# Squares of the decay on ScalarE, and other places and steps for splits, transposes and compressed scores

**Profile.** One profiled execution on the slowest core, in us unless ns is written; L12 is line 12 of the kernel. 1 busy time (PEld: TensorE's weight loads), 2 busy tenths in 40 slices (PEclk: granted clock), 3 DMA queues, 4 the chain that ended last, 5 costly groups with the idle time before them and its releaser, 6 DMA issues.

```text
span 3196.6 us, 41132 instructions
## 1 busy us (share of the span) xinstructions
PE 3018.4 (94%) x16349; PEld 2571.3 (80%) x16349; DVE 1659.3 (52%) x2849; ACT 1178.3 (37%) x2056; POOL 286.5 (9%) x274
## 2 busy tenths in 40 slices
PE   7999999887889999999888999999999999999999
PEld 5788888765778888887677888888888889888887
DVE  7767666668676666641445744222222655343333
ACT  4632223435673322331444643211112545442222
POOL 2410001001562000010000110000000100010001
PEclk9999999998999999999998999999999999899999
DMA  4235444242003444421000101111111210022231
GB/s 141 95 111 171 149 161 145 86 147 79 1 1 106 145 162 155 158 80 43 9 19 26 32 33 58 64 62 64 62 66 61 62 32 1 27 86 98 88 104 67
DMA packets 76286, 260.19 MB, mean 81 GB/s; under 512 B 8256, under 2 KB 12864, under 8 KB 75968
## 3 DMA queue, kind: packets, MB, share of 16 engines
q1 hardware_dynamic: 76096, 257.57, 24.1%
HBM read 255.44 MB, written 2.10 MB: 81 GB/s over the span
## 4 chain that ended last, share of the span: by engine, by line
PE 49%; DVE 3%; ACT 3%; issue 2%; DVEq 0%; ACTq 0%
PE PS L517 47%; PE PS L1416 2%; DVE SM L2450 0%; PE PS L1450 0%; ACT TMP L1423 0%; DVE PS L2250 0%; DVE SM L2120 0%; ACT TMP L1407 0%; ACT WH L439 0%; DVE QRS L1905 0%; DVE NKL L2174 0%; ACT PB L1423 0%; ACT PB L1407 0%; ACT N L2159 0%; DVE WL L445 0%
## 5 line engine op out<-in xcount | busy, mean ns | idle before, releaser
L439 ACT ACTIVATE WH<-RAW 128x1024 fp32r<-128x1024 f32 (+1 forms) x367 | 379.5, 1037 | 843.9 <-PE PS L517 557.6
L517 PE MATMUL PS<-UH,WH 128*128 128x512 f32 (+1 forms) x1664 | 602.4, 362 | 33.0 <-DVE UL L971 12.7
L445 DVE TENSOR_TENSOR WL<-RAW,WH 128x1024 fp32r<-128x1024 f32 (+1 forms) x367 | 446.4, 1220 | 340.2 <-ACT WH L439 329.3
L517 PE MATMUL PS<-UL,WH 128*128 128x512 f32 (+1 forms) x1664 | 590.7, 355 | 0.0
L517 PE MATMUL PS<-UH,WL 128*128 128x512 f32 (+1 forms) x1664 | 588.0, 353 | 0.0
L517 PEld LDWEIGHTS PS<-UH,WH 128*128 128x128 f32 x1664 | 317.6, 191 | 89.0 <-issue 16.3
L517 PEld LDWEIGHTS PS<-UL,WH 128*128 128x128 f32 x1664 | 317.5, 191 | 47.6 <-issue 5.9
L517 PEld LDWEIGHTS PS<-UH,WL 128*128 128x128 f32 x1664 | 316.4, 190 | 45.2
L658 POOL TENSOR_TENSOR ACC<-ACC,TMP 128x256 f32<-128x256 f32 (+1 forms) x108 | 117.6, 1104 | 2091.5 <-ACT TMP L648 2090.1
L517 PE MATMUL PS<-XSH,WH 128*128 128x512 f32 (+1 forms) x752 | 284.2, 378 | 5.2 <-ACT TMP L815 2.5
L517 PE MATMUL PS<-XSL,WH 128*128 128x512 f32 (+1 forms) x752 | 283.1, 376 | 0.0
(11 more groups left out here) (350 smaller groups left out, 5383.7 us busy)
## 6 DMA issues: line engine op xcount, KB each, us to landing
RAW<-in_mod_w SPq DMA_DIRECT2D x96, 512.0 KB, 3.3
RAW<-in_f_in SPq DMA_DIRECT2D x88, 512.0 KB, 3.4
RAW<-in_g_in SPq DMA_DIRECT2D x88, 512.0 KB, 3.2
RAW<-in_f_out SPq DMA_DIRECT2D x32, 448.0 KB, 3.8
RAW<-in_g_out SPq DMA_DIRECT2D x32, 448.0 KB, 3.1
RAW<-in_a_in SPq DMA_DIRECT2D x16, 512.0 KB, 3.9
RAW<-in_f_out SPq DMA_DIRECT2D x16, 512.0 KB, 4.0
RAW<-in_g_out SPq DMA_DIRECT2D x16, 512.0 KB, 3.2
```

The source lines that it names most:

```text
L439: act.e.activation(hi, raw, ACT.Copy).then_inc(wh.step(n, i), 1)
L445: dve.e.tensor_tensor(lo, raw, hi.bitcast(F32), ALU.subtract).then_inc(wl.step(n, i), 1)
L517: return pe.e.matmul(out, l, r, start=start, stop=stop)
```

**Timings so far.**

| what | us |
|---|---|
| median of three runs | 3192.96 |
| profiled execution: own time / span | 3198.71 / 3196.6 |
| TensorE busy in the span | 3018.4 (94%) |
| VectorE / ScalarE / GpSimd busy | 1659.3 / 1178.3 / 286.5 |

**Reference program.**

```python
def rg_lru(x, gate_w, gate_b, lam):            # recurrent layer of the first block
    ...
    log_a = -LRU_C * jax.nn.softplus(-lam.astype(jnp.float32)) * r
    a = jnp.exp(log_a)
    bterm = jnp.sqrt(-jnp.expm1(2.0 * log_a)) * (i * xf)
    ...
    _, h = lax.associative_scan(combine, (a, bterm), axis=1)

def nsa_single(args):                           # sparse attention of the first block
    ...
    s = jnp.einsum('tghd,cgd->tghc', qt, k_cmp).astype(jnp.float32) * scale
    p_cmp = masked_softmax(s, (cmp_last[None, :] <= t[:, None])[:, None, None, :])
    o_cmp = jnp.einsum('tghc,cgd->tghd', p_cmp.astype(v_cmp.dtype), v_cmp)
    ...

def mla_heads(...):                             # latent attention of the second block
    sc = jnp.einsum('bqhc,bkc->bhqk', q_lat, c_kv) + jnp.einsum('bqhr,bkr->bhqk', q_rope, k_rope)
    p = jax.nn.softmax(sc.astype(jnp.float32) * scale, axis=-1).astype(c_kv.dtype)
    ...

def swa_heads(...):                             # sliding-window attention of the second block
    # softmax over a sink, 256 context keys and a band of the 512 keys, 16 heads, 4 query blocks
    ...
    return o_lat @ w_out, ...
```

**Change tried.** In the recurrent layer the squares go from GpSimd to ScalarE, right behind the exp, and the decays are spread over four tiles of `a_in` (two each) instead of three (3, 3, 2). In the sparse attention the compressed scores take the place of `aux` that the first output does not take, and their products are issued in two parts, at the ends of steps `s + 3` and `s + 2` instead of all at `s + 2`. In the latent attention three slab splits go to other steps, VectorE's one step behind ScalarE's. In the sliding-window attention the transposes of a finished block come two steps later, from a buffer with two places instead of one.

```diff
-        "score": [("lin", 0), ("lin", 1)], "across": [("lin", 2)], "half": [("half", 0), ("half", 1)]},
+        "score": [("lin", 0), ("lin", 1)], "across": [("lin", 2)], "half": [("half", 0), ("half", 1)], "compressed": [("aux", 0)]},
...
     def decays_at(m):
-        return ((0, 1, 2), (3, 4, 5), (6, 7))[m] if m < 3 else ()
+        return (2 * m, 2 * m + 1) if m < 4 else ()
...
             act.e.activation(r, r, ACT.Exp, scale=NSP[:, m:m + 1]).then_inc(act_a.step("decay", m), 1)
+            act.wait_ge(act_a.after("decay", m), pool_a.after(m))
+            act.e.activation(SG[:, m, :], r, ACT.Square).then_inc(act_a.step("square", m), 1)
...
-            dve.wait_ge(act_a.after("tanh", m), pool_a.after("square", m))
+            dve.wait_ge(act_a.after("tanh", m), act_a.after("square", m))
...
-            for k in decays_at(m):
-                pool.wait_ge(act_a.after("decay", k), pool_a.after(k))
-                pool.e.tensor_tensor(SG[:, k, :], RG[:, k, :], RG[:, k, :], ALU.mult).then_inc(pool_a.step("square", k), 1)
...
-        nsa_compressed(pe, 0)
+        psum.rings["compressed"] = [psum.rings["aux"][(psum.turn["aux"] + 1) % 2]]
+        nsa_compressed(pe, 0, (0, 1, 2, 3))
...
+            if s + 3 in CMP[1:]:
+                nsa_compressed(pe, s + 3, (0, 1))
             if s + 2 in CMP[1:]:
-                nsa_compressed(pe, s + 2)
+                nsa_compressed(pe, s + 2, (2, 3))
...
-    def nsa_compressed(pe, n):
+    def nsa_compressed(pe, n, blocks):
...
-        o = psum.enter("half", "compressed", g)
-        pe.wait_ge(*psum.clear("compressed", g), act_q.after("kp", 1), dve_q.after("nsa", 2 * g + 1, 1, "lo"))
...
-        for q in range(4):
+        if blocks[0] == 0:
+            o = psum.enter("compressed", "compressed", g)
+            pe.wait_ge(*psum.clear("compressed", g), act_q.after("kp", 1), dve_q.after("nsa", 2 * g + 1, 1, "lo"))
...
+        for q in blocks:
...
-    AHEAD_AT = {9: 2, 20: 1, 31: 0}
+    AHEAD_AT = {5: 2, 17: 1, 29: 0}
...
-            if s in AHEAD_AT:
-                low(dve, "mla_w", 0, AHEAD_AT[s])
+            if s - 1 in AHEAD_AT:
+                low(dve, "mla_w", 0, AHEAD_AT[s - 1])
...
-            n = s - 4
+            n = s - 6
             if 0 <= n < len(SWA) and SWA[n][1] == 15:
-                flip_tensor(pe, ("swa", SWA[n][0]), OST2, 8, [fin.after("swa", n)])
+                flip_tensor(pe, ("swa", SWA[n][0]), OST2[:, SWA[n][0] % 2, :], 8, [fin.after("swa", n)])
```

More of the change, by code:

```diff
@@ L336, in body @@
     Q3 = at("Q3", V0 + 16 * KB, [128, 4, 16, 128], F32R)
-    OST2 = at("OST2", U0 + 44 * KB, [128, 1024])
+    OST2 = at("OST2", U0, [128, 2, 1024])
     PB2 = at("PB2", U0 + 32 * KB, [128, 4, 768])
@@ L1542, in nsa_tensor @@
                 nsa_transposes(pe, s - 3)
+            if s + 3 in CMP[1:]:
+                nsa_compressed(pe, s + 3, (0, 1))
             if s + 2 in CMP[1:]:
-                nsa_compressed(pe, s + 2)
-    def nsa_compressed(pe, n):
+                nsa_compressed(pe, s + 2, (2, 3))
+    def nsa_compressed(pe, n, blocks):
         g = NW[n].g
-        o = psum.enter("half", "compressed", g)
-        pe.wait_ge(*psum.clear("compressed", g), act_q.after("kp", 1), dve_q.after("nsa", 2 * g + 1, 1, "lo"))
-        mm(pe, o[:, 0:512].rearrange("p (t n) -> p t n", t=4), IDR[:, :], CMR[:, :].unsqueeze(1).to_broadcast([128, 4, 128]), True, False)
-        for q in range(4):
+        if blocks[0] == 0:
+            o = psum.enter("compressed", "compressed", g)
+            pe.wait_ge(*psum.clear("compressed", g), act_q.after("kp", 1), dve_q.after("nsa", 2 * g + 1, 1, "lo"))
+            mm(pe, o[:, 0:512].rearrange("p (t n) -> p t n", t=4), IDR[:, :], CMR[:, :].unsqueeze(1).to_broadcast([128, 4, 128]), True, False)
+        o = psum.at["compressed", g]
+        for q in blocks:
             c, x = slice(96 + 128 * g - 32 * q, 224 + 128 * g - 32 * q), Q2[:, q, 4 * g:4 * g + 4, :]
@@ L1555, in nsa_compressed @@
             last = mm(pe, o[:, 0:512], KPL[:, c], x, False, q == 3)
-        last.then_inc(score.step("compressed", g), 1)
+        last.then_inc(score.step("compressed", g, blocks[-1]), 1)
     def nsa_scores(pe, n):
@@ L1664, in compressed_scalar @@
     def compressed_scalar(act, g):
-        act.wait_ge(score.after("compressed", g), *([score.after("nsa", CMP[g - 1])] if g else []))
+        act.wait_ge(score.after("compressed", g, 3), *([score.after("nsa", CMP[g - 1])] if g else []))
         act.e.activation(CS[:, :], psum.at["compressed", g][:, 0:512], ACT.Copy).then_inc(act_q.step("compressed", g), 1)
@@ L2402, in swa_tensor @@
     def swa_tensor(pe):
-        for s in range(len(SWA) + 5):
+        for s in range(len(SWA) + 6):
             if s < len(SWA):
@@ L2444, in swa_vector @@
     def swa_vector(dve):
-        for s in range(len(SWA) + 4):
+        for s in range(len(SWA) + 6):
             n = s - 1
@@ L2459, in swa_vector @@
                 q, h = SWA[n]
-                dve.wait_ge(outp.after("swa", n), recip.after("swa", n), *([flip.after(("swa", q - 1), 4)] if q else []))
-                dve.e.tensor_scalar(OST2[:, 64 * h:64 * h + 64], psum.at["outp", "swa", n][:, 0:64], stat_of(n)[:, 4:5], None,
+                dve.wait_ge(outp.after("swa", n), recip.after("swa", n), *([flip.after(("swa", q - 2), 4)] if q > 1 else []))
+                dve.e.tensor_scalar(OST2[:, q % 2, 64 * h:64 * h + 64], psum.at["outp", "swa", n][:, 0:64], stat_of(n)[:, 4:5], None,
                                     ALU.mult).then_inc(fin.step("swa", n), 1)
                 psum.leave(("outp", "swa", n), fin)
-                if h == 15:
-                    flip_low(dve, ("swa", q), flipped_hi(q), flipped_lo(q), 8)
+            n = s - 6
+            if 0 <= n < len(SWA) and SWA[n][1] == 15:
+                q = SWA[n][0]
+                flip_low(dve, ("swa", q), flipped_hi(q), flipped_lo(q), 8)
     def tensor_engine(pe):
```

**Outcome.** The edit hardly moved the run time (-0.32%).

The kernel after the change takes 3185.73 us (median of 17 runs, 3178.21 to 3198.02), the kernel before 3195.47 us in the same comparison (17 runs, 3180.76 to 3204.75). The ratio is 0.9968 with a 95% interval from 0.9956 to 0.9979: about 10 us faster, at least 6.7 and at most 14. All ratios in this document are of fast runs; one of the twelve runs of the kernel with the squares back on GpSimd took 4285.18 us at a granted clock of 0.647 and is left out. The profiled execution after took 3191.76 us.

What follows compares the result with a forecast made beforehand. TensorE is busy 94% of the span, so the change can only win or lose in its gaps. Terms of +4, -1, -5 and -0.5 us sum to about -2.5 us, giving 3190 us, range 3181 to 3199.

Steps and rivals of the forecast that it cites:

- no change: Whole kernel: the sum of about -2.5 us, 0.1%, read as the same time, with a chance of 0.73.
- The term of the splits: Latent attention: moved splits remove TensorE's 3.80 us wait and something of the others, against perhaps 1 us each: -5 us.
- The squares: Recurrent layer: eight squares put 4.6 to 5.8 us into ScalarE's chain; scans and end of wait later: +4 us.
- The compressed scores: Sparse attention: three waits of 1.24 us go, a wait of some 2 us comes, later half cheaper: net -1 us.
- The sliding window: Sliding-window attention: the 1.50 us between transpose halves stays; the second buffer frees a wait that hardly exists: -0.5 us.

**Why the time lay in the predicted range and the gain was larger than forecast.**

The forecast was 3190 us, 2.5 us less than before and most likely no change, with a range of 3181 to 3199 us. The kernel took 3185.73 us, inside the range, but it is 10 us faster than the kernel before in the same comparison (ratio 0.9968, interval 0.9956 to 0.9979), four times the gain that was forecast and clear of the "no change" that the sum was read as. That the time lies inside the range is in part luck: the range is 18 us wide, and the parts whose size the traces settle come to 3 of the 10 us.

**The main cause, shown: the moved slab splits.** In the kernel before, VectorE's low part of a weight slab stood in the program ahead of the maximum of the next scores, waited 3.81 us for ScalarE's high part, and held up the maximum, the exp and so TensorE. With the splits in other steps, and VectorE's part one step behind ScalarE's, the low part finds its high part done. With this alone moved, the latent attention took 254.64 us instead of 261.39 us; over three traces with the old steps and five with the new ones it is 261.24 against 254.02 us, and the two groups do not overlap. The time of the whole kernel with this alone moved was about 5 us lower (ratio 0.9984, interval 0.9966 to 1.0001).

**The term of the splits was mis-sized.** The forecast let the wait of TensorE behind the middle split, 3.80 us, and something of the other two go, against 1 us of new delay for each split. This mechanism was right: 0.52 us of the wait is left. The forecast gave the splits 5 us in all, where the stage lost 7.2. Of the 5, the wait less three new delays is 0.8; the other 4.2 stood for the other two splits and the clock, and no row was given for them. Between the same two matmuls, the stretch about the middle split became 4.2 us shorter with the splits alone moved, 2.9 of standing and 1.3 of busy time, since the clock no longer falls in it (1.00 instead of 0.97). The third split was the one undervalued: the stretch about it went from 32.74 us at a clock of 0.84 to 28.65 at 1.00 with the splits alone, and to 29.54 at 0.95 in the changed kernel. With the old steps and a clock of 1.00, in the kernel with only the compressed scores changed, it was 30.45 us, so 1.8 us are the split's own wait, and up to 2.3 us come from the clock. The new delays measured 0.45 us for each split: three waits of TensorE of 0.77 us became 1.21 or 1.22.

**The squares: right in cost.** Forecast: eight squares put 4.6 to 5.8 us into ScalarE's chain, which everything behind the roots follows, and cost 4 us at its end. Measured: the first root starts 5.28 us later, the first scan only 3.64 us later, since in the kernel before it stood behind other work of VectorE and not behind the roots, and TensorE's wait for the first product of `a_out` is 11.14 us instead of 6.90. With the squares back on GpSimd and the rest of the change kept, the wait was 6.9 us again and the kernel took 0.9952 of the time before, the best of all that were run. By the traces this part of the change is a loss of about 4 us. The whole times bear it out in one pair of kernels, 0.9968 with the squares on ScalarE against 0.9952 without; with the sliding window as before in both it was 0.9975 with them and 0.9981 without, a difference well inside the intervals.

**The compressed scores: right in kind, 1 us off.** Forecast: three waits of 1.24 us go, waits of some 2 us come, net 1 us gained. Measured: the three waits of 1.24 us went, three waits of some 2.26 us for an output in the new place came, and the waits for the transposes' low parts, for which the forecast had no number, shrank from 14.6 to 11.0 us: 0.5 us less in all three kinds of wait; with this part alone the ratio was 1.0 (0.9983 to 1.0017), and the stage took 258.96 us against 258.76.

**The sliding window: the waits right, the time open.** Forecast: the wait of 1.50 us between the halves of the transposes stays, and half a microsecond is gained. The four waits did stay, 6.0 us in all. But the stages that traces settle, -7.2 us for the splits, +4.2 for the squares and nothing for the scores, come to -3 us, and the measured 10 are more. With the window's change alone the ratio was 0.9988 (0.9968 to 1.0008); undoing it raised the ratio from 0.9968 to 0.9975 in one kernel and from 0.9952 to 0.9981 in another. That points to some 5 us from the window, and the mean granted clock of the timed runs points the same way: it was higher with the window's change in these three comparisons, by 0.0021, 0.0009 and 0.0041, the first and the last clear of noise. No trace shows the way: the stage took 171 to 187 us without the change and 176 to 190 us with it, at clocks of 0.83 to 0.96, while TensorE stood in it for 10.12 to 12.18 us without and 9.95 to 12.92 us with the change. How the later transposes would make the clock fall less often remains open. The forecast's 0.5 us for this part rested on waits alone and may be the second step that was too small.

**What to carry to other kernels.**

A small helper task that one engine does for later use, and that waits for another engine, should not stand in the program ahead of an operation on which the pipeline runs: put its second half a step behind its first. What such a wait cost here, at the middle split, was 2.9 us of standing and 1.3 us of busy time at a lower clock; both are read by cutting the traces between the same two matmuls and comparing length, busy time and granted clock. And work that moves from an idle engine to one that is the gapless link of a chain can lengthen the chain by nearly its full duration, however lightly that engine is loaded on the average: ScalarE was busy 37% of the span and without a gap just there, and eight squares of 0.63 us made its chain 5.28 us and TensorE's wait 4.24 us longer.

**What the runs showed of the hardware.**

The same sliding-window work took from 171.19 us at a granted clock of 0.95 to 189.68 us at 0.83, in kernels in which TensorE stood there for 11.66 and 9.95 us: the longer one stood less, and the difference is busy time. A single trace of such a stage says little on a change of a few microseconds, while the latent attention repeated within 1.1 us in the five traces with the new steps.

VectorE's products of two SBUF tiles (128x512) took 0.69 us each with GpSimd idle after the change, and three of them 3.50 us before it, beside the squares on GpSimd. The Trainium skill's page "SBUF — State Buffer", section "Who interferes with whom", states that a VectorE instruction with two SBUF inputs contends with a GpSimd instruction that reads SBUF; the trace agrees. This relief brought the scans no sooner here, since VectorE then waited for ScalarE's squares, 11.7 us in eight waits, where it had waited 7.5 us in three before.
